# Spacing three weight loads of the MLP inside a gated mixer block

## What was changed

The waits ahead of two loads: w2 slab 0 also waits for 38 gate half units and w2 slab 2 for 43, so that the three loads between half unit 32 and half unit 48 are issued one by one.

```diff
             w1_load(0)
             q.wait_ge(sem["pe_gate"], 32)
             w1_load(1)
+            q.wait_ge(sem["pe_gate"], 38)
             q.wait_ge(sem["pe_br"], 32)
             w2_load(0)
+            q.wait_ge(sem["pe_gate"], 43)
             w2_load(2)
             q.wait_ge(sem["pe_gate"], 48)
             w1_load(2)
```

## The computation

```python
h = _rmsnorm(x, mix_pre_g[l]) * (1.0 + sc_m) + sh_m
...
y_pool = _pool_branch(u_pool, pool_w, pool_scale) @ w_branch_pool
y_ret = _retention_branch(q, k, v, g_ret, positions) @ w_branch_ret
gates = jax.nn.sigmoid(gate_logits + b_branch_gate).reshape(B, S, N_BRANCHES, D_MODEL)
merged = gates[:, :, 0] * y_pool + gates[:, :, 1] * y_ret
y = merged @ w_out
x = x + gt_m * _rmsnorm(y, mix_post_g[l])
h = _rmsnorm(x, ffn_pre_g[l]) * (1.0 + sc_f) + sh_f
y = jnp.square(jax.nn.relu(h @ w_ff1[l])) @ w_ff2[l]
x = x + gt_f * _rmsnorm(y, ffn_post_g[l])
```

## Where the time went without the edit

| what | before |
|---|---|
| time, median of 3 runs | 926.27 us (925.91 to 926.88) |
| profiled execution: time, span of the slowest core | 926.18 us, 924.6 us (core 0) |
| spans of the 8 cores | 916.4 (core 4) to 924.6 us; core 7: 924.5 us |
| TensorE busy, share of the span | 865.8 us, 94% |
| one half unit; one tile of the output projection | 1.73 + 0.86 us; 3.45 us |
| issues of w_ff in the stretch (core 0) | w1 slab 1 at 330.33, w2 slabs 0 and 2 from 331.19, w1 slab 2 at 393.25 us |
| ScalarE's wait for a load of stE, 320 to 420 us | 9.9 us, once |
| TensorE's wait for VectorE's product, 320 to 420 us | 4.8 us, once |
| matmuls from 360 to 375 us, cores 0 to 7 | 35, 45, 45, 35, 58, 48, 49, 40 |

### One profiled run, no edit

The page is one execution under the profiler, slowest core; times in us unless marked ns, Lnnn a source line. Parts: engine busy times, 40 slices in busy tenths (PEclk is TensorE's granted clock), DMA queues, the critical chain, the costliest instruction groups (busy, mean ns, idle before and its releaser), DMA issues.

```text
span 924.6 us, 13870 instructions; the slowest of 8 cores (916.4 to 924.6 us)
## 1 busy us (share of the span) xinstructions
PE 865.8 (94%) x4839; PEld 422.9 (46%) x4930; DVE 401.6 (43%) x792; ACT 371.0 (40%) x698; POOL 135.4 (15%) x162
## 2 busy tenths in 40 slices
PE   2489999999999997999999999999999999999996
PEld 1255456555444443444444444444444444444442
DVE  1257746666444353546544415433324323243112
ACT  3362356666724455854533422333223322333101
POOL 3242047887400010000010000000000000000000
PEclk9999999999999999899999999999999999999999
DMA  9999969960696278252599943200132002210021
GB/s 175 213 241 157 138 89 140 140 92 2 80 207 98 73 154 187 92 114 91 97 197 206 210 112 114 69 1 24 69 114 69 1 24 92 90 46 1 1 92 69
DMA packets 53029, 96.60 MB, mean 104 GB/s; under 512 B 2768, under 2 KB 34912, under 8 KB 52960
## 3 DMA queue, kind: packets, MB, share of 16 engines
q0 software_dynamic: 37520, 42.99, 33.3%
q1 hardware_dynamic: 15440, 52.70, 16.9%
HBM read 121.89 MB, written 16.79 MB: 150 GB/s over the span
## 4 chain that ended last, share of the span: by engine, by line
PE 82%; DMA 8%; DVE 3%; issue 2%; POOL 2%; ACT 2%; SPq 0%; DVEq 0%; ACTq 0%; POOLq 0%
PE ps L874 23%; PE ps L910 21%; PE ps L804 10%; PE ps L609 7%; PE ps L826 5%; PE ps L815 5%; DMA xf<-x 3%; PE ps L894 3%; DMA ada_s<-ada_w 3%; PE ps L664 2%; PE ps L598 2%; DMA stE<-x1d 1%; DMA x1d<-xs 1%; PE ps L642 1%; DVE hT L1157 1%
## 5 line engine op out<-in xcount | busy, mean ns | idle before, releaser
L910 PE MATMUL ps<-w,hidden 128*128 128x512 bf16 x876 | 193.8, 379 | 2.1 <-DVE tmp L1312 1.1
L874 PE MATMUL ps<-h2T,w 128*128 128x512 bf16 x753 | 165.5, 379 | 0.8
L910 PEld LDWEIGHTS ps<-w,hidden 128*128 128x128 bf16 x896 | 87.3, 98 | 104.9 <-issue 1.1
L1370 DVE TENSOR_TENSOR hidden<-relu 128x512 bf16<-128x512 f32 x128 | 87.7, 691 | 108.2 <-ACT relu L1105 108.2
L1105 ACT ACTIVATE relu<-ps 128x512 f32<-128x512 f32 x128 | 76.4, 597 | 137.6 <-PE ps L874 126.5
L874 PEld LDWEIGHTS ps<-h2T,w 128*128 128x128 bf16 x768 | 75.1, 98 | 90.6
L1034 ACT ACTIVATE junk<-ps 128x1024 bf16<-128x1024 f32 x32 | 32.7, 1023 | 189.5 <-PE ps L910 119.8
L1307 DVE RECIPROCAL stat<-stat 128x1 f32<-128x1 f32 x32 | 5.2, 164 | 198.7 <-ACT stat L1037 198.7
L804 PE MATMUL ps<-hT,gate_b 128*128 128x512 bf16 x250 | 61.4, 387 | 5.3 <-DVE esc L1338 4.8
L1062 ACT ACTIVATE esc<-ps,cc 128x512 f32<-128x512 f32 x64 | 42.2, 685 | 50.0 <-PE ps L804 49.8
L804 PE MATMUL ps<-hT,gate_a 128*128 128x512 bf16 x252 | 60.1, 379 | 0.2
(11 more groups left out here) (164 smaller groups left out, 1039.8 us busy)
## 6 DMA issues: line engine op xcount, KB each, us to landing
w<-w_ff POOLq DMA_DIRECT2D x16, 1024.0 KB, 17.5
xs<-x1d SPq DMA_DIRECT2D x24, 512.0 KB, 4.0
xf<-x SPq DMA_DIRECT2D x16, 512.0 KB, 9.4
xs<-x SPq DMA_DIRECT2D x16, 512.0 KB, 4.7
x1d<-xs SPq DMA_DIRECT2D x16, 512.0 KB, 3.0
out<-xs SPq DMA_DIRECT2D x16, 512.0 KB, 2.9
ada_s<-ada_w POOLq DMA_DIRECT2D x4, 1024.0 KB, 21.6
adaA<-ada_w POOLq DMA_DIRECT2D x4, 1024.0 KB, 11.5
```

The source lines that it names most:

```text
L874: ins = eng.matmul(ps[:, 4 + f % 2, :], lhsT=w1[s_][:, k, fo:fo + 128], rhs=h_t[:, k, :], start=k == 0, stop=k == 7)
L910: ins = eng.matmul(ps[:, yb + half, :], lhsT=hidden[f // 8][:, f % 8, tl * 128:(tl + 1) * 128], rhs=w2[s_][:, f % 4, half * 512:(half + 1) ...
L1370: eng.tensor_tensor(out=hidden[f // 8][:, f % 8, :], in0=relu_sc[min(b, 1)][f % 2][:], in1=relu_sc[min(b, 1)][f % 2][:], op=ALU.mult).then ...
```

## Timing with the edit

Run time went down by 0.59%.

The kernel took 921.02 us (median of 4; 920.35 to 921.63) against 926.46 us before: ratio 0.9941, interval 0.9924 to 0.9959, so 5.4 us faster.

A forecast was written before the change was run, and what follows sets the result against it. TensorE was taken to bound the kernel, broken by one stall in the gates' third block. Core 0's 7.6 us covers idle time and half clock; with core 7 losing 6.7, about 7 us gained gave 919.3 us, range 917.3 to 922.8.

The forecast's parts named there:

- The main cause: Third block of the gates: three slabs issued together fill the DMA engines until 360 us, slowing store and stE load.
- near their medians, as forecast: Store of x1d and load of stE: near medians of 3.0 and 5.6 us, they end about 14 us sooner.
- The path: Third gates block: store 10.54 us, queued stE load 11.96 us, ScalarE normalises at 363.17, gates' matmuls resume at 368.99.
- the time would end on the other side: If both delayed slabs delay their stE loads by 10 us or more: two 3 us stalls, about 928 us.
- The price of one slab: At the next two stE loads, a single slab should add some 5 us to store and load together.
- about 5 us of lateness are free: stE loads: TensorE stalled only 4.8 us for ScalarE's 9.9 us wait, so about 5 us of lateness costs nothing.
- The gain on the slowest core: Stall stretch: core 0 misses 35 matmuls, 7.6 us; core 7 loses 6.7; the slowest core gains about 7 us.
- The half clock: After the stall: six matmuls in 2.72 us, about twice usual; counted with the idle time in the 7.6 us.

## Afterwards

### Why the prediction was right, and which term was off

**The main cause is shown.** In the kernel before, three weight slabs of 1 MB each were asked for together. A store of a residual row tile (10.5 us) and the reload of a tile that stood behind it in SyncE's queue (12.0 us) both ran while the slabs filled the DMA engines (share 1.03 from 345 to 360 us); ScalarE, which works in order, waited up to 9.9 us for that reload with the gates' sigmoids behind it, and TensorE stood still for 2.5 to 4.8 us and then ran for a while at the lower clock on seven of the eight cores (granted clock 0.77 to 0.89 from 365 to 380 us). The block of 16 half units took 58.1 to 63.0 us. With the slabs spaced it takes 55.25 us on every core, and the gain is made there: the rest of the run after the block takes 531.50 us on average before and 531.71 after. The store and the reload that had stalled came down to near their medians, as forecast: from 10.5 + 12.0 to 2.8 + 5.1 us on core 0, 14.6 us less where the prediction had 14.

**The path was right, and it was broken at more than one link.** With the slabs still in a heap but the reload asked for ahead of the wait for the store, both transfers stayed slow (9 to 11 us each), but they ran side by side: the block took 55.25 us and the kernel 920.86 us. With the slabs in a heap and ScalarE's and VectorE's work on the reloaded tile moved one channel tile later, it took 55.43 us and 921.05 us. So the slabs themselves cost the block 0.2 us at most; what cost was that ScalarE waited in order behind two slow transfers in series.

**What counts is whether the slabs cover both transfers of the series, not how many are asked for at once.** With the third slab alone held back, and two still issued together, the block took 55.25 us too: the pair was issued some 9 us before the store and was over at most 2.6 us after the reload began. With the second and third issued as a pair six half units later, some 1.5 us before the next store, the pair covered that store (10.5 us) and its reload (11.4 us), ScalarE waited 6.6 to 9.7 us, the block took 58.2 to 62.4 us and the kernel was no faster (ratio 1.0008). The prediction had said that the time would end on the other side if each of the two delayed slabs held up a reload by 10 us or more, with two stalls in place of one. It didn't happen in the change because each of them covers only one of the two transfers: on the slowest core the first of them met a store (10.0 us) with a free reload after it (4.6 us), the second met a reload (9.9 us) after a store of 4.0 us.

**The price of one slab was about right, in part by luck.** The prediction gave a lone slab some 5 us on store and reload together, beside their medians of 3.0 and 5.6 us, and no working for it. After, the store and reload that met the first delayed slab took 12.8 to 15.0 us together on the eight cores, 4.2 to 6.4 more than the medians; those that met the second took 10.5 to 13.9 us, 1.9 to 5.3 more. The prediction also held that about 5 us of lateness are free, and that was read from a row: ScalarE's waits of up to 3.3 us cost TensorE nothing (after, and with the third slab alone held back), and in the two traces of the kernel before and the one with the pair, waits of 5.7 to 9.9 us cost it 1.4 to 4.8 us, 4.0 to 5.2 less each time.

**The gain on the slowest core was put too high, because one execution was taken for the kernel.** The prediction took 7 us, from the matmuls missing on cores 0 and 7 of one trace, and came to 919.3 us; measured was a gain of 5.4 us, to 921.02, still inside the range. (It put the other cores at 2.7 to 7.8 us and core 7 at 6.7; 70 matmuls less the counts give 2.6 to 7.6 and 6.5, which moves nothing.) For that execution the loss was read rightly: 62.92 - 55.25 = 7.7 us on core 0, 61.93 - 55.25 = 6.7 us on core 7. With each core's own loss taken off its span, its slowest core would come to 917.8 us, 6.8 less than 924.6. In a second trace of the kernel before, the slowest core arrived at the block at 333.62 us and lost only 59.87 - 55.25 = 4.6 us in it, and the same sum gives 920.6 us for the slowest, 4.3 less than 924.9. The measured gain lies between the two. The slowest core is set by the sum of its arrival at the block and its loss in it, and both vary; over the two traces the mean loss of a core is 4.95 us. After the change the loss is gone, and the cores differ by their arrival (327.9 to 332.2 us) and by up to 1.2 us in the rest of the run. The later average arrival in the first trace after (330.65 against 329.40 us) is not the change's: the second traces had it the other way round, 329.80 against 330.47.

**The half clock is part of the loss.** On core 0 of the kernel before (windows of 5 us: length, matmul, weight load, VectorE, ScalarE, GpSimd, granted clock, DMA share, GB/s):

```profile
360.00:365.00 5.00, 4.20 (x20) 1.71 (x18) 0.00 (x0) 1.75 (x3) 0.00 (x0) 1.00 0.34 122
365.00:370.00 5.00, 1.01 (x3) 0.43 (x4) 2.66 (x5) 4.88 (x8) 0.00 (x0) 0.77 0.68 210
370.00:375.00 5.00, 4.78 (x14) 1.74 (x13) 3.56 (x6) 4.88 (x8) 0.00 (x0) 0.55 0.00 0
375.00:380.00 5.00, 5.00 (x25) 2.27 (x24) 3.09 (x6) 4.16 (x5) 0.00 (x0) 1.00 0.57 187
```

TensorE stood still for 4.8 us and came back at the lower of its two levels, 1.2 GHz: 6 matmuls took 2.72 us, 0.45 us each against 0.216 us at 2.4 GHz. Of the 7.7 us lost, 4.8 are the wait; the other 2.9 are put to the clock, by difference. Core 4, with two waits of 2.5 us together, kept a clock of 1.00 and lost 2.85 us in all.

### What to carry to other kernels

Look for an engine that works in order and has a wait for a small DMA between the operations that feed TensorE; a large transfer that TensorE needs only much later can stall it through that wait. Space large transfers so that none covers two small transfers in series, or take the small ones out of series (issue the reload before the wait for the store), or put the waiting work later: each of the three cured the stall here by itself. Before you turn one core's loss into a gain for the kernel, look at what the other cores, and a second execution, add to theirs.

### What was not expected of the hardware

A 512 KB store that ran beside slab traffic took much the same time however many slabs were in flight. Over the eight cores it took 8.2 to 10.5 us behind one slab and 8.3 to 10.5 us behind two, issued some 1.5 us before it, and 9.1 to 11.1 us behind three, issued some 9 us before it, against a median of 3.0 us over the run. A lone slab in the trace of after took 9.8 to 13.9 us from issue to landing, and a store issued about 10 us after one took 2.6 to 5.9 us. Why two or three slabs cost a store hardly more than one, no run here shows. The Trainium skill (DMA: Bandwidth & Descriptors, section "Issuing engines are not separate DMA queues") says that transfers run on the same 16 DMA engines and interleave whichever engine started them; the traces agree in that a store of SyncE's queue takes some 10 us beside slabs that GpSimd issued. What share a queue gets beside another, these runs don't show.
